# Reordered attention entry, merged masked matrices, and a boundary walk one tile ahead with constant products on TensorE

**Profiler page.** One profiled execution on the slowest core, in us unless ns is written; L12 is line 12 of the kernel. 1 busy time (PEld: TensorE's weight loads), 2 busy tenths in 40 slices (PEclk: granted clock), 3 DMA queues, 4 the chain that ended last, 5 costly groups with the idle time before them and its releaser, 6 DMA issues.

```text
span 2038.2 us, 26205 instructions
## 1 busy us (share of the span) xinstructions
PE 1945.4 (95%) x10784; PEld 1578.9 (77%) x10784; DVE 1164.4 (57%) x1622; ACT 1002.7 (49%) x1413; POOL 24.3 (1%) x57
## 2 busy tenths in 40 slices
PE   5999999999999999899999999799898999989998
PEld 3788777777777768577766787688687888989997
DVE  3565445545555334765555433766555678668874
ACT  4533346545654223543333333644355688566663
POOL 2000000000000000000000000000000000000000
PEclk9999999999999999899999999899999999999999
DMA  8211111122233554145454533121222354545553
GB/s 310 66 55 53 57 55 60 62 78 93 93 95 103 186 183 148 52 135 199 163 198 163 176 104 106 52 73 55 75 84 72 125 161 147 173 145 166 185 180 122
DMA packets 67990, 244.96 MB, mean 120 GB/s; under 512 B 7696, under 2 KB 8736, under 8 KB 67872
## 3 DMA queue, kind: packets, MB, share of 16 engines
q1 hardware_dynamic: 64736, 232.81, 34.6%
q0 software_dynamic: 1696, 5.24, 0.8%
q10 hardware_dynamic: 1440, 5.24, 0.7%
HBM read 242.21 MB, written 1.05 MB: 119 GB/s over the span
## 4 chain that ended last, share of the span: by engine, by line
PE 73%; DVE 15%; ACT 5%; DMA 3%; issue 3%; SPq 0%; ACTq 0%; DVEq 0%
PE ps L1454 52%; PE ps L1444 4%; DVE wlo L833 4%; PE ps L1389 3%; DVE fa L862 2%; DMA wada<-in_w_ada 2%; ACT whi L438 2%; PE ps L1489 2%; PE ps L1706 2%; PE ps L1796 2%; PE ps L1727 1%; DVE state L1177 1%; DMA wraw<-in_weights 1%; PE ps L1620 1%; PE ps L1630 1%
## 5 line engine op out<-in xcount | busy, mean ns | idle before, releaser
L833 DVE TENSOR_TENSOR wlo<-wraw,whi 128x1024 fp32r<-128x1024 f32 x352 | 429.5, 1223 | 403.4 <-ACT whi L438 402.5
L438 ACT ACTIVATE whi<-wraw 128x1024 fp32r<-128x1024 f32 x352 | 371.4, 1056 | 377.9 <-PE ps L1454 193.7
L1454 PE MATMUL ps<-hh,whi 128*128 128x512 f32 (+1 forms) x1664 | 381.2, 351 | 1.9 <-ACT l_ti L772 1.8
L1454 PE MATMUL ps<-hl,whi 128*128 128x512 f32 (+1 forms) x1664 | 375.0, 348 | 0.0
L1454 PE MATMUL ps<-hh,wlo 128*128 128x512 f32 (+1 forms) x1664 | 344.0, 348 | 1.9 <-DVE wlo L833 1.9
L1454 PEld LDWEIGHTS ps<-hh,whi 128*128 128x128 f32 x1664 | 274.5, 191 | 58.7 <-issue 22.6
L1454 PEld LDWEIGHTS ps<-hl,whi 128*128 128x128 f32 x1664 | 277.1, 191 | 40.2 <-issue 3.6
L1454 PEld LDWEIGHTS ps<-hh,wlo 128*128 128x128 f32 x1664 | 269.6, 190 | 40.4 <-issue 3.0
L862 DVE SCALAR_TENSOR_TENSOR fa<-ps,par,fa 128x510 f32<-128x510 f32 (+1 forms) x176 | 100.1, 610 | 27.8 <-ACT fa L516 26.2
L1454 PE MATMUL ps<-bh,whi 128*128 128x512 f32 (+1 forms) x384 | 89.3, 354 | 0.0
L1454 PE MATMUL ps<-bl,whi 128*128 128x512 f32 (+1 forms) x384 | 82.2, 336 | 0.0
(11 more groups left out here) (285 smaller groups left out, 2556.6 us busy)
## 6 DMA issues: line engine op xcount, KB each, us to landing
wraw<-in_weights SPq DMA_DIRECT2D x352, 512.0 KB, 3.5
wada<-in_w_ada SPq DMA_DIRECT2D x80, 512.0 KB, 5.0
ada_first<-in_w_ada ACTq DMA_DIRECT2D x10, 512.0 KB, 16.6
wgate<-in_w_gate POOLq DMA_DIRECT2D x16, 256.0 KB, 2.8
ada_first<-in_w_ada SPq DMA_DIRECT2D x6, 512.0 KB, 23.9
x<-in_xt SPq DMA_DIRECT2D x4, 512.0 KB, 9.9
out_x<-x SPq DMA_DIRECT2D x4, 256.0 KB, 2.2
par<-in_params POOLq DMA_DIRECT2D x1, 370.0 KB, 8.0
```

The costliest lines, as they stand in the source:

```text
L438: A_(whi[u % HI][:], wraw[RING_W[u] % RAW][:], ACT.Copy).then_inc(s_hi, 1)
L833: V.tensor_tensor(wlo[s][:], wraw[s][:], whi[u % HI][:].bitcast(F32), ALU.subtract).then_inc(s_lo, 1)
L1454: ins = mm(dst[:, r, c:], w[:, kk, r * P:(r + 1) * P], x_[:, UK * h + kk, c:], start=h == 0 and k in (0, 2) and kk == 0, stop=h == m - 1 a ...
```

**Starting point.**

| | us |
|---|---|
| time, median of 3 (lowest to highest) | 2046.06 (2041.23 to 2046.12) |
| profiled execution, its own time | 2039.92 |
| span of the profiled execution | 2038.2 |
| TensorE busy | 1945.4 (95%) |
| VectorE busy | 1164.4 (57%) |
| ScalarE busy | 1002.7 (49%) |
| mean granted TensorE clock | 0.985 |

**Computes.**

```python
def rms_norm(x, g):
    xf = x.astype(jnp.float32)
    y = xf * lax.rsqrt(jnp.mean(jnp.square(xf), axis=-1, keepdims=True) + NORM_EPS)
    return (y * g.astype(jnp.float32)).astype(x.dtype)
...
    def step(s, inp):                       # GLA, one chunk of 64 positions, one direction
        qd, ki, ke, vc, tot = inp
        att = jnp.where(lower_tri, jnp.einsum('bhtd,bhsd->bhts', qd, ki), 0.0)
        o = jnp.einsum('bhts,bhsv->bhtv', att, vc) + jnp.einsum('bhtd,bhdv->bhtv', qd, s)
        s = jnp.exp(tot[..., 0, :])[..., None] * s + jnp.einsum('bhsd,bhsv->bhdv', ke, vc)
        return s, o
...
    for d in range(2):                      # forward and backward, summed
        ...
        o_lat = o_lat + f(ol)
...
    for l in range(DEPTH):
        ...
        h_l = modulate(rms_norm(x, g_pre_mix), mod_l[0], mod_l[1])
        p_l = split_proj(h_l @ w_in[l])
        ...
        x = x + mod_l[2] * rms_norm(y_l, g_post_mix)
        ...
        h_l = modulate(rms_norm(x, g_pre_ffn), mod_l[3], mod_l[4])
        x = x + mod_l[5] * rms_norm(conv_ffn(h_l, ...), g_post_ffn)
```

**Modification.** GLA's score products are made for the two 64 by 64 blocks of the diagonal alone, the two directions' masked matrices are added on VectorE into `atts`, and the product with the values is made once instead of twice. At the boundary VectorE adds the first tile of the last pair to the sums, so that each of the three sums takes two products instead of three; all of them stand behind the last pair. Behind them TensorE multiplies constants (5 products, 3 in the second layer) into a bank that nobody reads. VectorE's walk makes the low part one tile behind the scaling instead of two. `first_pairs` runs the high products one tile ahead of the others, and covers both halves of both pairs. At the entry of attention two of the four norm sums go ahead of a wait, and three parts move from before the first scores to behind them; some edges go behind the squares. A table of ScalarE's functions is loaded right after each Silu of `r`.

```diff
+        atts = tiles("atts", M + 50, 1)
...
                     A_(pair_[:, :, c0:], pair_[:, :, c0:], ACT.Silu).then_inc(s_rs, 1)
+                    act.preload_act_table_set(LN_EXP)
...
-                    if k == 2 or k == 5:
-                        hi(u0 + 2 + k // 5)
+                    if k == 2 or k == 4:
+                        hi(u0 + 1 + k // 2)
...
-                            if even:
+                            if h == 0:
                                 edge(v)
                             if h + 2 < AQ:
                                 tile_square(AKV + h + 2)
+                            if even and h:
+                                edge(v)
                         elif not even:
                             edge(v + 1)
                         out_hi(k)
                         if k == first:
-                            if not even:
-                                edge(v)
                             if h + 2 < AQ:
                                 tile_rstd(AKV + h + 2, 7)
-                            if even:
-                                edge(v + 1)
+                            edge(v + 1 if even else v)
...
+                def add_first_tile(j, ready_, count):
+                    v = sums_of[name][0][j][:, 0, c0:]
+                    dve.wait_ge(ready_, count)
+                    return V.tensor_tensor(v, v, sums_of[name][2][j][:, 0, c0:], ALU.add)
...
-                cross(l, name, 6, 7, sums_of[name][2][2])
+                cross(l, name, 6, 7, sums_of[name][2][2]).then_inc(s_tadd, 1)
+                add_first_tile(0, s_tsq, 2 * m + 1)
+                add_first_tile(1, s_tsq, 2 * m + 2)
+                add_first_tile(2, s_tadd, 2 * m + 1).then_inc(s_tadd, 1)
                 lo(LATE[m])
...
-                for k in range(KT + 2):
+                for k in range(KT + 1):
                     if k < KT:
                         branch_tile(m, k, src, name, c0)
                         residual_tile(m, k, src, c0)
                         scaled_tile(n, k, dst, h0, root2[name])
-                    if k > 1:
-                        low_tile(n, k - 2, dst, h0)
-                        if k - 2 == 2 or k - 2 == 5:
-                            lo(u0 + 2 + (k - 2) // 5)
+                    if k:
+                        low_tile(n, k - 1, dst, h0)
+                        if k - 1 == 2 or k - 1 == 4:
+                            lo(u0 + 1 + (k - 1) // 2)
...
-                        V.copy_predicated(attm[:, d].rearrange("p (t c) -> p t c", c=P)[:, v],
-                                          KEEP[:, d:d + 1].broadcast_to([P, (TOK - c0) // P, P]),
-                                          ps[:, 4 + d].rearrange("p (t c) -> p t c", c=P)[:, v]).then_inc(s_attm, 1)
+                        ins = V.copy_predicated(attm[:, d].rearrange("p (t c) -> p t c", c=P)[:, v],
+                                                KEEP[:, d:d + 1].broadcast_to([P, (TOK - c0) // P, P]),
+                                                ps[:, 4 + d].rearrange("p (t c) -> p t c", c=P)[:, v])
+                    link(ins)
+                    V.tensor_tensor(atts[:, 0, c0:], attm[:, 0, c0:], attm[:, 1, c0:], ALU.add).then_inc(s_attm, 1)
...
-                for kk in range(UK):
+                for kk in range(UK + 1):
                     for p in range(2):
-                        tile_part(u + p, kk, n)
+                        if kk < UK:
+                            tile_part(u + p, kk, n, (0,))
+                    if kk == 0:
+                        continue
+                    for p in range(2):
+                        tile_part(u + p, kk - 1, n, (1, 2))
                     if n == 0:
-                        if kk in (1, 2):
-                            ada_pick(kk + 1)
-                        if kk < 2:
-                            first_rounds(kk + 2)
-                for kk in range(UK):
-                    tile_part(u + 2, kk, n)
+                        if kk in (2, 3):
+                            ada_pick(kk)
+                        if kk < 3:
+                            first_rounds(kk + 1)
+                for p, kk in ((0, 0), (0, 1), (1, 0), (0, 2), (1, 1), (0, 3), (1, 2), (1, 3)):
+                    tile_part(u + 2 + p, kk, n, (0, 1, 2))
...
-                for t in range(2):
-                    ins = mm(ps[:, bank, c0:], ones[:], sums_of[name][2][j][:, t, c0:], start=False, stop=t == 1)
-                ins.then_inc(done, 1)
+                mm(ps[:, bank, c0:], ones[:], sums_of[name][2][j][:, 1, c0:], start=False, stop=True).then_inc(done, 1)
 
             def last_pair(l, name):
 
-                u, early = LAST_UNIT[PAIR_AT[l, name, 3]], c0_of(l) == 0
+                u = LAST_UNIT[PAIR_AT[l, name, 3]]
                 banks = SUM_BANKS[:1 if 2 * l + (name == "down") == 2 * DEPTH - 1 else 3]
                 steps = [(v, k) for ks in ((0, 1, 4), (2, 3, 5)) for v in (u - 1, u) for k in ks]
-                for n, (v, k) in enumerate(steps):
-                    if early and n == (10 if name == "out" else 9):
-                        for bank, j in banks:
-                            early_sum(l, name, bank, j)
+                for v, k in steps:
                     part(v, k)
                 for bank, j in banks:
-                    if not early:
-                        early_sum(l, name, bank, j)
+                    early_sum(l, name, bank, j)
                     last_sum(l, name, bank, j)
+                if len(banks) == 3:
+                    pe.wait_ge(s_ada, 4 + 7 if (l, name) == (0, "out") else ADA_CHUNKS)
+                    for _ in range(5 if c0_of(l) == 0 else 3):
+                        mm(ps[:, 4, :], ones[:], scanmask[:].rearrange("p n c -> p (n c)"), start=True, stop=True)
...
-                            c = slice(t * P, (t + 1) * P)
-                            ins = mm(ps[:, 4 + d, c], gl_ki[:, d, c], gl_qd[:, d, c], start=True, stop=True)
+                            for j in range(2):
+                                c = slice(t * P + j * CHUNK, t * P + (j + 1) * CHUNK)
+                                ins = mm(ps[j * CHUNK:(j + 1) * CHUNK, 4 + d, c], gl_ki[:, d, c], gl_qd[:, d, c], start=True,
+                                         stop=True, tile_position=(0, j * CHUNK))
...
-                        for d in range(2):
-                            mm(ps[:, 4 + t // 2, DV * (t % 2):DV * (t % 2 + 1)], attm[:, d, t * P:(t + 1) * P], gv[:, t, vals],
-                               start=d == 0 and t % 2 == 0, stop=False, skip_group_check=True)
+                        mm(ps[:, 4 + t // 2, DV * (t % 2):DV * (t % 2 + 1)], atts[:, 0, t * P:(t + 1) * P], gv[:, t, vals],
+                           start=t % 2 == 0, stop=False, skip_group_check=True)
...
-                parts(u0 + 3, 0, 6)
...
-                pe.wait_ge(s_on, HEADS * (l + 1))
                 for t in range(4):
+                    if t == 2:
+                        pe.wait_ge(s_on, HEADS * (l + 1))
                     tile_stat(t, 4 + t)
                     parts(ua, 2 + t, 3 + t)
-                parts(ua, 6, 8)
+                parts(ua, 6, 7)
                 for t in range(4):
                     pe.wait_ge(s_aln, A_TILES * l + t + 1)
                     tile_swap(t, 4 + t)
-                    parts(ua, 8 + t, 9 + t)
+                    parts(ua, 7 + t, 8 + t)
                 wait_pair_taken(pe, l, "akv", 1)
                 pe.wait_ge(s_arope, A_TILES * l + 4)
                 scores(0)
+                parts(ua, 11, 12)
+                parts(ub, 0, 2)
                 for h in range(AQ):
-                    b = 15 * h
+                    b = 15 * h + 2
...
-                parts(u + 3, 0, 6 * (2 * FT - 3))
+                parts(u + 4, 0, 6 * (2 * FT - 4))
```

More of the change, by code:

```diff
@@ L151, in build @@
         one, eps = sb("one", [P, 1]), sb("eps", [P, 1])
+        gstat = sb("gstat", [P, 2, TOK // P])
         mx = sb("mx", [P, 4, 2])
@@ L199, in build @@
         lr = at("lr", M + 49, [2 * LRP, TOK])
-        gstat = at("gstat", M + 50, [P, 2, TOK // P])
+        atts = tiles("atts", M + 50, 1)
         prob = [tiles(f"prob{i}", M + 8 + 2 * i, 2) for i in range(2)]
@@ L275, in build @@
         s_half, s_xs, s_yt = sem("first_tile_of_last_pair"), sem("x_squares_added"), sem("branch_tiles_made")
+        s_tsq, s_tadd = sem("first_tile_squares"), sem("first_tile_added")
         s_c_gain, s_S0 = sem("first_gains_made"), sem("first_sum_copied")
@@ L575, in boundary @@
                 act.wait_ge(s_half, m + 1)
-                A_(squares[:, 0, c0:], pair_[:, 0, c0:], ACT.Square)
+                A_(squares[:, 0, c0:], pair_[:, 0, c0:], ACT.Square).then_inc(s_tsq, 1)
                 branch(l, name, 3, 0).then_inc(s_yt, 1)
@@ L579, in boundary @@
                     act.wait_ge(s_yt, 4 * m + 4)
-                    A_(scaled_squares[:, 0, c0:], branches[:, 0], ACT.Square)
+                    A_(scaled_squares[:, 0, c0:], branches[:, 0], ACT.Square).then_inc(s_tsq, 1)
```

(36 more changed lines are left out.)

**Effect.** The kernel now needs 1.7% less time.

| | before | after |
|---|---|---|
| time, median of 4 (lowest to highest), us | 2045.05 (2041.23 to 2046.12) | 2011.01 (2005.30 to 2013.27) |
| ratio, 95% interval | | 0.9833 (0.9812 to 0.9854) |
| the same beside the experiments, us | 2041.95 (7 runs) | 2014.11 (4 runs) |
| ratio, 95% interval | | 0.9858 (0.9843 to 0.9873) |
| profiled execution, us | 2039.92 | 2013.27 |

The account below looks back on a forecast made before the run. The prediction took TensorE as the bound nearly everywhere, with VectorE's walk setting the end at boundaries. Terms of 17 + 9 + 6 = 32 us, shaded to 29, took 2046 to 2017 us, range 2003 to 2033.

Parts of the forecast that it names:

- the largest term: The three boundaries and the start and last sum: a gain of 17 us of the 32 us summed.
- 32 before it was shaded to 29: Whole kernel: boundaries 17, attention 9 and GLA 6 us make 32, lowered to 29 for new waits.
- Boundaries: 17 us expected: Gain of 5 us at the first, 6 at the second, 3 at the third, 3 at start and last sum.
- The premise: At a boundary VectorE's walk sets the end: busy 6.56 of 7.00 and 5.72 of 6.00 us while TensorE waits 5.73 us.
- an other side: Split GLA products no shorter, VectorE's add delaying chunk states, walk swallowing the boundary's gain: about 2055 us; slower given 0.04.
- they fit in the wait, as forecast: At a boundary, the five constant products, 4.5 us, fit in TensorE's 5.73 us wait.
- the clock cannot shorten the walk: At the boundaries, VectorE's four passes per tile stay, so a faster TensorE clock cannot shorten its walk.
- Attention: 9 us expected: At attention's entry, matmuls fill waits of 2.28 and 3.09 us, similar in the first layer; with clock and earlier squares, 9 us.
- GLA: 6 us net expected: In GLA, 10 us off TensorE from merged matrices, less about 4 given back: net 6 us.
- halved as forecast: In GLA, the merged matrices halve the 22.0 us group, taking 10 us off TensorE.
- what the split score products and the add give back, 4 us: In GLA, split products, twice as many and half as wide, and VectorE's extra add cost about 4 us.

**Why the time came where it was forecast, though the largest term was wrong.**

The forecast was 2017 us; 2011 and 2014 us were measured, 1.4 to 1.7% below the kernel before. The main cause of the gain is attention, 19 us, and in it TensorE's order at the entry: with that order alone put back the kernel took 0.9939 of the time before instead of 0.9858, 16.5 us more. GLA gave 11 us (0.9912 with it put back). The boundaries, from which 17 us were expected, gave nothing that can be told from zero (0.9865 with all of their changes put back). The three sum to 31 us, where the forecast had 32 before it was shaded to 29. That the total came out is luck: the boundaries gave 16 us less than forecast, attention and GLA 15 us more.

- **Boundaries: 17 us expected, 1.4 us measured. This is the step that failed.** The premise was read rightly: VectorE's walk over the 8 tiles sets the end. The conclusion was not drawn to the end. The forecast took the walk's length as unchanged and counted a gain from the second pair's two halves running inside it; for the costs of the new order it had no term beyond a shading of 3 us over all parts.

  First, the walk became longer: 26.0, 26.0 and 17.5 us at the three boundaries against 24.9, 24.2 and 15.8. Most of that is the last low part, which follows one tile behind and now waits 1.60, 1.61 and 0.88 us for ScalarE (0.63 us at the first before, nothing at the others). Second, the fuller order only moved TensorE's long wait for VectorE. Before, it was for the first tile's low part (2.38, 2.60 and 1.61 us). Now it is for the low part of tile 5 (2.19, 2.47 and 1.98 us), ahead of which VectorE makes the second weight unit's low part (1.22 us), and at the first boundary the clock falls behind it (0.90 and 0.83 in 13 us). Third, with both pairs ending side by side, nothing covers the emptying of the first pair's banks, and at the first and third boundary TensorE waits 1.7 and 1.5 us at the start of the next unit. Fourth, in these two the sums wait 1.05 and 1.44 us for the added VectorE passes (0.69 us at the first before, for the squares).

  With walk and order put back but the shorter sums and constant products kept, the kernel took 0.9837, 4.3 us less than the change by time and 6.7 us by the traces; the walk is back at its old length, and the waits for the banks are gone. So the shorter sums, with the products, gain some 5 us, and the new walk and order lose about as much. The forecast had named an other side: slow split products, held-up chunk states, and an unshortened walk that swallows the boundaries' gain. The last of the three came true.

- **The constant products: they fit in the wait, as forecast, and are worth nothing.** They keep the clock at 1.00 where it was 0.64 and 0.57, but with them left out the kernel took 0.9845, no more than with them (0.9858). Faster matmuls only reach the wait for VectorE earlier. The forecast said that the clock cannot shorten the walk; the runs bear that out.

- **Attention: 9 us expected, 19 us measured.** The term was sized from the waits at the two entries. By the traces the new order at the entries gave 6.0 us there. Missed was what the same order, with three parts moved behind the first scores, does to the loops over the heads, another 10.8 us by the traces: with the entry's old order the loop's scores wait 3.73 us for the rotated heads in one place, and the granted clock is 0.83 and 0.91 in two stretches of 30 and 60 us where it is 1.00 and 0.97 with the change. The edges put behind the squares are worth 6.7 us when they alone are put back (a wait of 4.5 us for the rotated heads in the second layer then returns); the two overlap. How much of the loops' gain is waits and how much is clock was not taken apart.

- **The load of ScalarE's table right behind each Silu** was no term of the forecast. On reading the two traces it looked like the cause of the loops' gain, since it replaces 16 loads of 1.28 us by 8; without it the kernel took 0.9861 against 0.9858, so 16 loads instead of 8 cost nothing that can be told from zero here. Under "What ACT_TABLE_LOAD costs" the Trainium skill's page "ScalarE: Activation LUTs" gives about 1283 ns for one load; the trace agrees (1283 ns mean).

- **GLA: 6 us net expected, 11 us measured.** The products with the values, made once instead of twice, halved as forecast (22.0 to 11.7 us). The mis-sized part is what the split score products and the add give back, 4 us: they give back nothing. The add on VectorE (2.8 us in all in the first layer, 1.7 in the second) makes no wait on TensorE in the list of waits, TensorE's waits for the chunk states stay at 3.2 us, and the split products became faster, 7.3 us busy in all instead of 12.1. Together that is 15 us off TensorE's busy time; why the time gained 11, with an uncertainty of some 5, was not taken apart. The timelines of TensorE of one head, before and after, with the row behind each to show when it was done:

```profile
124.62 1.95 PE L1595 MATMUL ps<-gl_qd,gl_ki 128*128 128x128 f32 x16
126.32 1.17 PE L1454 MATMUL ps<-hh,wlo 128*128 128x512 f32 x4
```

```profile
121.83 1.15 PE L1611 MATMUL ps<-gl_qd,gl_ki 128*64 128x64 f32 x32
122.91 1.19 PE L1465 MATMUL ps<-hh,wlo 128*128 128x512 f32 x4
```

From 1.70 to 1.08 us, although there are 32 instructions instead of 16; the granted clock is 1.00 in both stretches.

**What to carry to other kernels.**

Where another engine's chain ends a stretch, count its passes first: here work that only made TensorE arrive earlier (a kept clock, a fuller order) returned nothing, and a reordering that put one more pass ahead of the awaited one, and left the last pass to wait for the other engine, cost time. Where TensorE itself has gaps between dependent small steps, as in attention, a few independent matmuls held back for them can pay more than the gap that they fill: here 6.0 us at the entries and 10.8 us in the loops behind them, where the granted clock also stayed higher (0.97 against 0.91). And check the terms of a sum one by one: here the total held by luck while its largest term was off by nearly all of its size.

**What the runs showed of the hardware that was not expected.**

Products of 64 by 64 blocks, alternately in two column groups, ran at 34 ns from start to start (1.08 us for 32), against 106 ns for the 128-wide ones (1.70 us for 16): less than a third, for half the columns. The Trainium skill's page "TensorE: Matmul & The Clock Gate", under "Part 3: Packing small matmuls — row/col tiling", says that matmuls at different tile positions run concurrently in one array; the trace agrees in that halving the width alone would make 53 ns, an estimate from the 106, since a 512-wide instruction takes 0.43 us, four times as long. That the two column groups overlap is not shown by itself: no run made the narrow products in one group.

A kept clock of 1.00 over the 19 us behind the first boundary's constant products (835 to 854 us), bought with 4.45 us of them, changed the time by less than the measurement can tell (0.9858 with them, 0.9845 without).
